# State sums of a Mamba-2 branch: two tiles at a time in split fp32r, and a moved own tile

## What was changed

The state sums now take two x tiles at once and run as three products of fp32r parts (high x high, high x low, low x high): 21 matmuls of 256 columns for a pair instead of 14 fp32 matmuls of 128 columns. VectorE therefore makes the high and low part of B straight from PSUM, and of x in two more operations per half (`split_turned`). The state sum moves one step later (two for the last tile) and stands only at every second x tile, and so does the copy out of PSUM. Segment work of a later group (`at_seg`) moves three steps later. In TensorE's order the own tile of step 4n+1 is issued ahead of step 4n's row quarter, so two own tiles stand before a row tile's first quarter and none before its second. The buffer room is cut anew.

```diff
-def at_state(b): return at_conv(b) + (4 if b < LAST_X else 6)
+def at_state(b): return at_conv(b) + (5 if b < LAST_X else 8)
...
-    return AT_SAM_VALUES + 2 if g == 0 else at_ssd(g - 1, 3) + 4
+    return AT_SAM_VALUES + 2 if g == 0 else at_ssd(g - 1, 3) + 7
...
+def pairs_before(b):
+    return x_tiles_before(b) // 2
+def ends_pair(b):
+    return 0 <= X_TILES[b] < ZT and X_TILES[b] % 2 == 1
...
+        b_hi, b_lo = (sb(n, [P, PRE], F32R) for n in ("b_hi", "b_lo"))
+        xw = sb("xw", [P, 4 * P])
+        x_hi, x_lo = (sb(n, [P, NPC, 2, P], F32R) for n in ("x_hi", "x_lo"))
...
   row_taps (VectorE), inside the loop over taps:
+                    if j == (1 if b < LAST_X else KS - 1) and b > 1 and X_TILES[b - 1] < ZT:
+                        split_turned(b - 1, 1)
...
   keep_turned (VectorE):
-                if x_tiles_before(b):
-                    dve.wait_ge(st_done, x_tiles_before(b))
...
-                    dve.tensor_copy(b_tok[:, c0 * P:c1 * P], src).then_inc(xw_kept, 1)
+                    dve.tensor_copy(b_hi[:, part], src).then_inc(b_high, 1)
+                    dve.wait_ge(b_high, 2 * (n - ZT) + half + 1)
+                    dve.tensor_tensor(b_lo[:, part], src, b_hi[:, part].bitcast(F32), ALU.subtract).then_inc(xw_kept, 1)
...
+                    if x_tiles_before(b) or half:
+                        dve.wait_ge(x_low, 2 * x_tiles_before(b) + half)
...
+            def split_turned(b, half):
+                m = x_tiles_before(b)
+                c0, c1 = (0, 4) if half == 0 else (4, NPC)
+                x = xw[:, 0:(c1 - c0) * P].rearrange("p (c d) -> p c d", d=P)
+                dve.wait_ge(xw_kept, 2 * (b - 1) + half + 1)
+                if pairs_before(b):
+                    dve.wait_ge(st_done, pairs_before(b))
+                dve.tensor_copy(x_hi[:, c0:c1, m % 2, :], x).then_inc(x_high, 1)
+                dve.wait_ge(x_high, 2 * m + half + 1)
+                dve.tensor_tensor(x_lo[:, c0:c1, m % 2, :], x, x_hi[:, c0:c1, m % 2, :].bitcast(F32), ALU.subtract).then_inc(x_low, 1)
...
-                        dve.tensor_copy(h_t[:, n * P:(n + 1) * P], m0[:, 384:512]).then_inc(st_read, 1)
+                        dve.tensor_copy(h_t[:, (n - 1) * P:(n + 1) * P], m0[:, 256:512]).then_inc(st_read, 1)
...
   sum_state (TensorE):
                 pe.wait_ge(xw_kept, 2 * b)
-                for c in range(NPC):
-                    mm = pe.matmul(m0[:, 384:512], chunk(b_tok, c), chunk(xw, c), start=c == 0, stop=c == NPC - 1)
+                pe.wait_ge(x_low, 2 * x_tiles_before(b + 1))
+                for n, (bt, x) in enumerate(((b_hi, x_hi), (b_hi, x_lo), (b_lo, x_hi))):
+                    for c in range(NPC):
+                        mm = pe.matmul(m0[:, 256:512], chunk(bt, c), x[:, c, :, :], start=n == 0 and c == 0, stop=n == 2 and c == NPC - 1)
...
   TensorE's loop (whole_tile is the own tile with its waits, as before):
+            for t in range(NT):
+                s = t - T_MAIN
+                if not (0 <= s < N_MAIN and s % PER_X == 1):
+                    whole_tile(t)
+                if 0 <= s < N_MAIN and s % PER_X == 0:
+                    whole_tile(t + 1)
                 if 0 <= s < N_MAIN:
                     row_part(s)
...
-                    if s == at_state(b) and X_TILES[b] < ZT:
+                    if s == at_state(b) and ends_pair(b):
                         sum_state(b)
```

More of the change, by code:

```diff
@@ L214, in build_program @@
 def build_program():
-    nc = bass.Bass("TRN2", target_bir_lowering=False)
+    nc = bass.Bass("TRN2", target_bir_lowering=False, dynamic_dma_scratch_size=1024)
     din = lambda n, s: nc.dram_tensor(n, s, F32, kind="ExternalInput").ap()
@@ L281, in build_program @@
         kv_room = sb("kv_room", [P, 4096])
-        room = sb("room", [P, 2 * ROW + 2 * PRE])
+        room = sb("room", [P, 2 * ROW])
+        with nc.sbuf_tensor("norm_room", [P, ROW + NM], F32) as norm_room:
+            pass
+        b_hi, b_lo = (sb(n, [P, PRE], F32R) for n in ("b_hi", "b_lo"))
+        xw = sb("xw", [P, 4 * P])
+        x_hi, x_lo = (sb(n, [P, NPC, 2, P], F32R) for n in ("x_hi", "x_lo"))
         rs_row = sb("rs_row", [P, ROW])
@@ L335, in build_program @@
         x_raw, cv = room[:, 0:ROW], room[:, ROW:2 * ROW]
-        b_tok, xw = room[:, 2 * ROW:2 * ROW + PRE], room[:, 2 * ROW + PRE:]
-        n_even, n_odd, n_t0 = room[:, 0:ROW], room[:, ROW:2 * ROW], room[:, 2 * ROW:3 * ROW]
+        n_even, n_odd, n_t0 = room[:, 0:ROW], room[:, ROW:2 * ROW], norm_room[:, 0:ROW]
         n_t = [n_t0, n_t1[:]]
-        rs_own, rs_mem = rs_row[:, PRE:], room[:, 3 * ROW:3 * ROW + NM]
+        rs_own, rs_mem = rs_row[:, PRE:], norm_room[:, ROW:]
         chunk = lambda v, c: v[:, c * P:(c + 1) * P]
@@ L385, in build_program @@
         turned, xw_kept, st_done, st_read = (sem(n) for n in ("turned", "xw_kept", "st_done", "st_read"))
+        b_high, x_high, x_low = (sem(n) for n in ("b_high", "x_high", "x_low"))
         att_scored, att_biased, att_exp, att_normed = (sem(n) for n in ("att_scored", "att_biased", "att_exp", "att_normed"))
@@ L868, in keep_turned @@
                 dve.wait_ge(turned, 2 * (b - 1) + half + 1)
-                if x_tiles_before(b):
-                    dve.wait_ge(st_done, x_tiles_before(b))
                 src = m0[:, 0:(c1 - c0) * P]
                 if n >= ZT:
-                    dve.tensor_copy(b_tok[:, c0 * P:c1 * P], src).then_inc(xw_kept, 1)
+                    if pairs_before(b):
+                        dve.wait_ge(st_done, pairs_before(b))
+                    part = slice(c0 * P, c1 * P)
+                    dve.tensor_copy(b_hi[:, part], src).then_inc(b_high, 1)
+                    dve.wait_ge(b_high, 2 * (n - ZT) + half + 1)
+                    dve.tensor_tensor(b_lo[:, part], src, b_hi[:, part].bitcast(F32), ALU.subtract).then_inc(xw_kept, 1)
                 else:
                     dve.wait_ge(decay_ready, 2)
-                    dve.tensor_tensor(xw[:, c0 * P:c1 * P].rearrange("p (c h d) -> p c h d", h=2, d=HD),
+                    if x_tiles_before(b) or half:
+                        dve.wait_ge(x_low, 2 * x_tiles_before(b) + half)
+                    dve.tensor_tensor(xw[:, 0:(c1 - c0) * P].rearrange("p (c h d) -> p c h d", h=2, d=HD),
                                       src.rearrange("p (c h d) -> p c h d", h=2, d=HD),
@@ L1130, in _ @@
                             keep_turned(b, half)
-                    if s == at_state(b) + 1 and X_TILES[b] < ZT:
+                    if s == at_state(b) + 1 and ends_pair(b):
                         n = X_TILES[b]
-                        dve.wait_ge(st_done, x_tiles_before(b + 1))
-                        dve.tensor_copy(h_t[:, n * P:(n + 1) * P], m0[:, 384:512]).then_inc(st_read, 1)
+                        dve.wait_ge(st_done, pairs_before(b + 1))
+                        dve.tensor_copy(h_t[:, (n - 1) * P:(n + 1) * P], m0[:, 256:512]).then_inc(st_read, 1)
                 if s == at_conv(LAST_X):
@@ L1142, in _ @@
                 attention(s)
+                split = [(b, s - at_turn(b, 0) - 1) for b in range(1, NX)
+                         if X_TILES[b] < ZT and (s == at_turn(b, 0) + 1 or b == LAST_X and s == at_turn(b, 1) + 1)]
+                early = any(s == at_ssd(g, 4) + 2 for g in range(GROUPS - 1)) or s > at_conv(LAST_X)
+                for b, half in split if early else ():
+                    split_turned(b, half)
                 for g in range(GROUPS):
                     ssd(g, s)
+                for b, half in () if early else split:
+                    split_turned(b, half)
             dve.wait_ge(res_root, 1)
@@ L1258, in turn_prefix @@
                     pe.wait_ge(mem_root, 2)
-                if half == 0 and x_tiles_before(b):
-                    pe.wait_ge(st_read, x_tiles_before(b))
+                if half == 0 and pairs_before(b):
+                    pe.wait_ge(st_read, pairs_before(b))
                 for c in range(*((0, 4) if half == 0 else (4, NPC))):
@@ L1340, in ssd @@
                     pe.wait_ge(ssd_mixed, 2 * (g + 1))
-                    pe.wait_ge(st_read, 4 * (g + 1))
+                    pe.wait_ge(st_read, 2 * (g + 1))
                     for pair in range(HG // 2):
@@ L1368, in _, with whole_tile @@
             keep_warm(WARM_UP)
-            for t in range(NT):
-                s = t - T_MAIN
+            def whole_tile(t):
                 kind, i = TILES[t]
@@ L1436, in _ @@
                     ssd(g, s)
-            pe.wait_ge(st_read, ZT)
+            pe.wait_ge(st_read, ZT // 2)
             pe.wait_ge(res_summing, KT - 2)
```

## The computation

```python
xbc, new_buf_s = causal_conv(sxbc, buf_s, conv_s_w, conv_s_b)   # 4 taps
xbc = jax.nn.silu(xbc)
xs, bm, cm = jnp.split(xbc, [SSM_INNER, SSM_INNER + SSM_GROUPS * SSM_STATE], axis=-1)
...
st = jnp.einsum('bclgn,bclghp->bcghpn', bf, xdt * decay[..., None])   # B^T (x * weights), summed over tokens
```

## Baseline

| | before |
|---|---|
| device time, median of 3 | 612.56 us |
| profiled execution: its time, its span on the slowest core | 613.01 us, 610.8 us |
| granted TensorE clock, mean of a core | 0.996 to 0.998 |
| busy: PE, DVE, ACT, POOL | 600.5, 333.8, 192.7, 110.7 us |
| chain that ended last | PE 96% |
| sum_state matmuls (L1269), 224 records | 27.6 us busy |
| one tap (L861), 128x1028 | 1395 ns |
| scaling a half of turned pieces (L876), 128x512 or 128x384 | mean 625 ns |
| idle time of PE put down to a releaser, all of them | 1.6, 1.5, 0.7, 0.3, 0.3 us |

### One profiled run, no edit

The page is one execution under the profiler, slowest core; times in us unless marked ns, Lnnn a source line. Parts: engine busy times, 40 slices in busy tenths (PEclk is TensorE's granted clock), DMA queues, the critical chain, the costliest instruction groups (busy, mean ns, idle before and its releaser), DMA issues.

```text
span 610.8 us, 12935 instructions; the slowest of 8 cores (607.8 to 610.8 us)
## 1 busy us (share of the span) xinstructions
PE 600.5 (98%) x4646; PEld 586.2 (96%) x4646; DVE 333.8 (55%) x655; ACT 192.7 (32%) x315; POOL 110.7 (18%) x115
## 2 busy tenths in 40 slices
PE   7999999999999999999999999999999999999995
PEld 7998899999999999999999999999999999999995
DVE  3779578474343377466647547664643664654112
ACT  5467632242424242124412112441232252401012
POOL 0000012121111131133214113321311340120001
PEclk8999999999999999999999999999999999999999
DMA  7997655565224334354333345433334443779991
GB/s 220 335 322 251 210 205 211 195 204 194 91 87 165 102 115 133 127 189 123 134 120 127 129 131 166 137 136 124 130 130 131 158 119 105 259 214 302 295 302 68
DMA packets 28733, 105.33 MB, mean 172 GB/s; under 512 B 3936, under 2 KB 5632, under 8 KB 28160
## 3 DMA queue, kind: packets, MB, share of 16 engines
q1 hardware_dynamic: 28528, 103.99, 51.6%
q10 hardware_dynamic: 144, 0.52, 0.2%
HBM read 99.66 MB, written 4.85 MB: 171 GB/s over the span
## 4 chain that ended last, share of the span: by engine, by line
PE 96%; DMA 1%; DVE 1%; issue 1%; ACT 0%; DVEq 0%; SPq 0%; ACTq 0%
PE xp L1233 37%; PE ob L1215 33%; PE xp L1215 5%; PE m L1269 4%; PE m L1262 3%; DMA kv_room<-mem 1%; PE ob L1177 1%; PE m L1346 1%; PE xp L1192 1%; PE ob L1192 1%; PE xp L1177 1%; PE ob L1180 1%; PE xp L1197 1%; PE ob L1197 1%; PE xp L1249 1%
## 5 line engine op out<-in xcount | busy, mean ns | idle before, releaser
L1215 PE MATMUL ob<-u_own,raw 128*128 128x129 f32 (+1 forms) x1408 | 172.6, 276 | 0.5 <-DVE own_q L783 0.3
L1215 PEld LDWEIGHTS ob<-u_own,raw 128*128 128x128 f32 x1408 | 165.4, 191 | 4.2 <-issue 4.1
L706 POOL TENSOR_TENSOR row_lo<-raw,row_hi 128x256 fp32r<-128x256 f32 x80 | 72.3, 904 | 376.1 <-ACT row_hi L550 376.0
L1233 PE MATMUL xp<-u_hi,row_hi 128*128 128x344 f32 x480 | 108.3, 334 | 0.0
L1233 PE MATMUL xp<-u_hi,row_lo 128*128 128x344 f32 x480 | 101.7, 320 | 0.0
L1233 PE MATMUL xp<-u_lo,row_hi 128*128 128x344 f32 x480 | 101.6, 320 | 0.0
L861 DVE SCALAR_TENSOR_TENSOR room<-room,par_sb 128x1028 f32<-128x1028 f32 x60 | 83.7, 1395 | 25.5 <-ACT room L570 21.3
L550 ACT ACTIVATE row_hi<-raw 128x256 fp32r<-128x256 f32 x80 | 33.1, 414 | 197.4 <-PE xp L1233 190.2
L1233 PEld LDWEIGHTS xp<-u_lo,row_hi 128*128 128x128 f32 x480 | 80.7, 188 | 0.0
L1233 PEld LDWEIGHTS xp<-u_hi,row_lo 128*128 128x128 f32 x480 | 80.4, 188 | 0.0
L1233 PEld LDWEIGHTS xp<-u_hi,row_hi 128*128 128x128 f32 x480 | 77.2, 189 | 0.0
(11 more groups left out here) (281 smaller groups left out, 650.7 us busy)
## 6 DMA issues: line engine op xcount, KB each, us to landing
raw<-w_main SPq DMA_DIRECT2D x80, 640.0 KB, 3.9
raw<-w_out SPq DMA_DIRECT2D x44, 512.0 KB, 5.5
raw<-w_head SPq DMA_DIRECT2D x23, 512.0 KB, 10.3
x_row_sb<-x_row SPq DMA_DIRECT2D x4, 896.0 KB, 13.5
kv_room<-cs_rows SPq DMA_DIRECT2D x4, 512.0 KB, 5.2
kv_room<-mem SPq DMA_DIRECT2D x2, 512.0 KB, 9.0
own<-keys SPq DMA_DIRECT2D x1, 1024.0 KB, 5.5
own<-vals SPq DMA_DIRECT2D x1, 1024.0 KB, 7.5
```

Of the source, the lines that this page charges most:

```text
L706: pool.tensor_tensor(row_lo[r][:], raw[t % RAW_SLOTS][:, KT * P:], row_hi[r][:].bitcast(F32), ALU.subtract).then_inc(row_low, 1)
L1215: mm = pe.matmul(bank(t)[:, 0:n], raw[t % RAW_SLOTS][:, k * P:(k + 1) * P], v, start=k == 0 and first_out(t), stop=k == KT - 1 and last_ou ...
L1233: mm = pe.matmul(xp[:, p, 0:PIECE], wt, u[:, k, p * PIECE:(p + 1) * PIECE], start=k == 0 and n == 0, stop=k == KT - 1 and n == 2)
```

## On the chip

The edit hardly moved the run time (+0.15%).

| | before | after |
|---|---|---|
| device time, median of 20 runs each | 612.71 us | 613.51 us |
| ratio of the times | | 1.0015 (95% interval 1.0008 to 1.0022) |
| span of the profiled execution, slowest core | 610.8 us | 612.3 us |
| busy PE, DVE | 600.5, 333.8 us | 597.0, 367.2 us |
| chain that ended last, share of PE | 96% | 89% |

The account below looks back on a forecast made before the run. TensorE was taken to bound the kernel, busy 600.5 of 610.8 us. Cheaper sums (4.8 us) and fewer turns (1.4 us) save 6.2 us together, less half a microsecond for waits: 606.8 us, range 604.9 to 610.0.

Parts of the forecast that it names:

- The rate of the new sums: TensorE's state sums: 21 fp32r matmuls at 0.120 us each, 2.52 us a sum, saving 4.8 us in all.
- The saving from fewer turns between fp32 and fp32r: TensorE at row tiles: some 16 of 20 turns, each costing 0.09 us, fall away, saving 1.4 us.
- half a microsecond for small waits: Allowance for small waits of TensorE, half a microsecond taken off the predicted saving.
- the PSUM bank of the first of the two own tiles: Tight place: VectorE reads this bank about 9 us after starting the scaling; TensorE wants it some 9.5 us after.
- The other side: VectorE falls behind, TensorE waits 0.4 to 0.5 us or more at each of 20 row tiles; about 615 us, 0.06 slower.

Follow-up runs that it names:

- first three variants: The changed kernel with own tiles in the old order (ratio 0.9998), with the last state sum one step earlier (1.0003), and with both edits (0.9990).

## Looking back

### Why the prediction missed

The prediction was 606.8 us, 1% faster; the kernel became 0.15% slower. The sums on TensorE became cheaper by 4.9 us as forecast, but TensorE then waited for ScalarE at own tiles moved forward, for VectorE's copy of the last state, and for the chain of the last row tile: 6.8 us came back where half a microsecond had been allowed.

- **The rate of the new sums was right.** Sixteen fp32 sums of 1.56 us were to become eight of 2.52 us; they take 2.51. That is 4.9 us less for TensorE.
- **The saving from fewer turns between fp32 and fp32r was wrong, 1.4 us against nothing.** It was read from the first three fp32r matmuls behind an fp32 tile, which take 0.09 us longer. With two row quarters back to back that 0.09 is indeed gone, but two own tiles back to back take 3.54 us against 1.70 to 1.73 each when alone, 0.1 us more. A row tile without a sum, from its last turning to the next row tile's first, took 16.35 us before and 16.33 after, and 16.31 in the changed kernel with the own tiles in the old order. A cost read at one side of a boundary has to be read at its other side too.
- **The main cause is the step "I take off half a microsecond for small waits": 6.8 us of waits came back, more than the 4.9 saved.** From the first to the last turning of a row tile the sums alone are worth 5.8 us, and the stretch went only from 413.76 to 412.71. Of the 4.8 us that came back there, 2.9 vanish (409.8 us, read on four cores at granted clock 1.00 on another chip) when the own tile is moved at two row tiles only. Another 1.6 is the last row tile: its stretch took 11.28 us before and 11.31 after, though a state sum of 1.56 us had been taken out of it, because scaling, convolution and SiLU of that tile set its length and no longer TensorE. The remaining 0.3 is as long as one wait of 0.31 us for VectorE's reading of an own tile, which stands in that trace. Behind the last turning 2.0 us came back, of which 1.56 is the wait for VectorE's copy of the last state. With that sum one step earlier the stretch is 1.0 us shorter.
- **The wrong bank was looked at.** The prediction followed the PSUM bank of the first of the two own tiles and found 0.5 us to spare; no wait arose there. The second own tile waits for the other bank, of the tile ahead of the last quarter. ScalarE reads that one behind rounding the next weights and a table load, and at one place behind two exponentials of the first group's segment work as well, whose place the change left alone. So before the change the bank stood free only 2.3 and 3.1 us behind the last quarter at two such places, and the second tile was due 2.1 us behind it. This cost nothing when one own tile stood there and a quarter (2.9 us) followed. The move without the new sums shows it by itself: 2.1 us more in the main stretch, and 12.6 us more (426.4 against 413.8) where the segment work of later groups still stood in ScalarE's way too.
- **The tight place of VectorE was the row tile's scaling.** With the own tiles in the old order TensorE waited 0.55 and 1.06 us for it at two row tiles, and the kernel as a whole stood at 0.9998 of the time before. The moved tile removes these waits and brings slightly longer ones for ScalarE. That part of the change is a trade of one wait for another.
- **The other side was named too weakly.** The prediction put VectorE falling behind at 615 us with 6%, and didn't name ScalarE at all. Rivals were looked for at the engine whose work grew, and not at the one whose deadline moved forward.

Here is the wait, in the changed kernel, ScalarE and PE in one timeline of core 0:

```profile
212.37 1.04 ACT L687 ACTIVATE kv_room<-kv_room 128x1024 f32<-128x1024 f32 x1
212.49 1.95 PE L1254 MATMUL ob<-u_own,raw 128*128 128x129 f32 x16
...
213.31 0.40 ACT L563 ACTIVATE row_hi<-raw 128x256 fp32r<-128x256 f32 x1
213.73 1.28 ACT L625 ACT_TABLE_LOAD   x1
...
215.02 0.28 ACT L625 ACTIVATE own<-ob 128x129 f32<-128x129 f32 x1
...
215.56 1.71 PE L1254 MATMUL ob<-u_own,raw 128*128 128x133 f32 x13 [1.11 <-ACT own L625]
```

The first own tile starts at 212.49 and needs 1.7 us; ScalarE comes from the second of two exponentials, rounds weights, loads a table for 1.28 us and reads the bank at 215.02, and the second tile starts at 215.56. The Trainium skill (ScalarE: Activation LUTs, What ACT_TABLE_LOAD costs) gives 1283 ns for such a load, which the trace has to the hundredth, and adds a drain of 1380 ns; here the activation starts at 215.02, 0.01 us behind the load's end, and the load 0.02 us behind the end of the rounding, so no drain is seen at this place.

And here the chain of the last row tile, after, core 0:

```profile
514.10 0.49 PE L1301 MATMUL m<-consts_sb,room 128*128 128x128 f32 x3
...
515.31 1.22 DVE L857 TENSOR_TENSOR room<-xp,rs_row 128x1032 f32<-128x1032 f32 x1
...
517.27 1.25 ACT L583 ACTIVATE room<-room,par_sb 128x1032 f32<-128x1032 f32 x1 [7.44 <-DVE room L863]
...
518.62 4.08 DVE L874 SCALAR_TENSOR_TENSOR room<-room,par_sb 128x1028 f32<-128x1028 f32 x3 [1.28 <-ACT room L583]
...
522.77 1.28 ACT L588 ACT_TABLE_LOAD   x1 [1.98 <-DVE room L874]
524.07 0.95 ACT L588 ACTIVATE room<-room 128x896 f32<-128x896 f32 x1
...
525.41 0.63 PE L1301 MATMUL m<-consts_sb,room 128*128 128x128 f32 x4 [0.71 <-ACT room L588]
```

And the same before, core 0, with the state sum in it:

```profile
513.03 0.49 PE L1262 MATMUL m<-consts_sb,room 128*128 128x128 f32 x3
...
514.24 1.22 DVE L844 TENSOR_TENSOR room<-xp,rs_row 128x1032 f32<-128x1032 f32 x1
...
515.15 1.73 PE L1269 MATMUL m<-room 128*128 128x128 f32 x14
...
523.00 0.95 ACT L575 ACTIVATE room<-room 128x896 f32<-128x896 f32 x1
...
524.31 0.63 PE L1262 MATMUL m<-consts_sb,room 128*128 128x128 f32 x4 [0.29 <-issue]
```

Each link starts within about 0.1 us of the end of the one ahead, but for three small copies of VectorE between scaling and convolution. From scaling to SiLU it takes 8.76 us in both kernels, so VectorE's splitting did not lengthen it. TensorE's share of that stretch shrank, and it stood idle instead: 0.41, 0.29 and 0.71 us, where before the change it did so once, for 0.29.

What stays open: the two stretches add to 1.9 us more (-1.05 and +2.97), the device time grew by about 0.9 (0.15%). In the profiled executions the time beyond the span was 2.2 us for the kernel before and 1.5 to 1.6 for the changed kernel and its first three variants. Their smaller scratch room for DMA (`dynamic_dma_scratch_size`) is one difference; it wasn't tried alone. How the 0.4 us behind the last turning that the copy does not explain divides wasn't followed up either, and no run took the load off the last row tile's chain.

### What to carry to other kernels

When the bounding engine runs at 98%, a gain on it is worth only what the others can follow: for each stretch, compute how early the others must now be done, the last tile and the tail above all. Moving an instruction forward moves forward every resource it takes, so look up who frees each of them and what stands ahead of that in that engine's program. Where two orders have waits at different places, choose by place: moving the tile at two row tiles of twenty beat both uniform orders by 2 us or more in the stretch concerned.

### What the hardware showed

- A wait of TensorE can cost more than it lasts. With only the own tiles moved, busy time by windows, core 1 (columns: window, its us, busy us and count of PE, PEld, DVE, ACT, POOL, granted clock, DMA share, GB/s):

```profile
283.60:287.20 3.60, 0.04 (x2) 0.04 (x1) 0.73 (x2) 3.57 (x6) 0.72 (x1) 0.97 0.52 191
287.20:289.00 1.80, 1.80 (x8) 1.80 (x9) 0.83 (x1) 1.40 (x2) 0.26 (x1) 0.50 0.00 0
289.00:291.00 2.00, 2.00 (x13) 2.00 (x12) 1.90 (x2) 0.00 (x0) 1.86 (x2) 0.65 0.00 0
291.00:296.00 5.00, 5.00 (x38) 5.00 (x38) 2.53 (x7) 1.46 (x3) 1.19 (x2) 1.00 0.42 134
```

  Behind 3.56 us of idleness the granted clock was 0.50, the lower level of 1.2 GHz, and the next own tile took 3.38 us in place of 1.73: 1.65 us on top. It was back at 1.00, 2.4 GHz, at 291. The changed kernel's waits of 1.11 and 1.56 us brought none of this: its clock is 1.00 in all 25 us windows from 0 to 600 us.
- VectorE's writing of the low parts of 128x512 takes 0.69 us at most places. With the own tiles in the old order it took 1.58 us at 378.50 on core 4, and 1.58 or 1.59 us at the same place on the other seven cores, while GpSimd was at work on operations of the same step; at one more place it took 1.04 us on every core. In the changed kernel it took 1.04 us at two places. These longer ones may have helped to make the scaling late in the old order; why they were slow wasn't tried.
